# Hybrid decoder step on one core: four weight slots for the experts where there were six

## The chip, the cores and the metric

One program on one core of a Trainium2 chip. The metric is the device time of one execution in microseconds (us), median of several runs. TensorE is the matmul engine, VectorE (DVE), ScalarE (ACT) and GpSimd (POOL) do the rest; SyncE (SP) issues most DMAs, and GpSimd issues the indirect ones. All DMAs of the core share 16 DMA engines.

## What is computed

One layer of a decoder trunk for 1024 prompt tokens and 8 sample tokens, width 1024, in float32: token mixing (a short convolution and gated linear attention side by side), cross-attention into 256 memory tokens, then a mixture of experts. Each token goes to one of 4 groups, and inside it to 2 of 4 experts:

```python
hid = jax.nn.silu(jnp.einsum('nd,edf->nef', xt, w_gate)) * jnp.einsum('nd,edf->nef', xt, w_up)
hid = hid * combine.astype(hid.dtype)[..., None]        # zero but for a token's two experts
y = jnp.einsum('nef,efd->nd', hid, w_down)
```

There are 16 experts; each has w_gate and w_up (1024 x 256) and w_down (256 x 1024), three times 1 MiB. A final RMSNorm follows.

## The kernel before

The change lies in the last stage, the experts. Up to there (some 820 us) the kernel projects, mixes and attends; that part isn't touched. At its end the router's results are turned into tables: which token rows belong to which step.

The expert stage runs 20 **steps**, in four rounds of five (`MAIN = EG * (NG + 1)`). Round i handles the i-th expert of each of the 4 groups. Steps 0, 1, 3 and 4 of a round take one expert each with up to 128 gathered token rows; step 2, the **shared** step, takes all four experts of the round with 32 rows each, for rows that didn't fit and for the sample tokens. An expert is known here by its place p (0 to 15) in the order of loading; p = 4i + g is the expert of group g in round i. `experts_of` gives the experts of a step, `last_step(p)` the last step that uses p: that is the shared step for the first two of a round, and steps 3 and 4 of the round for the others.

A step on TensorE is `gate_up` (L849, or L853 in the shared step), the transposes of the next step's rows (L841), `down` of the step before (L871, or L876 for the shared step), and `hid_transpose` (L860). `down(st)` increments `moe_done`; it runs in the middle of step st+1. `gate_up` is preceded by `weights_here(st)`, which waits on `wt_in` for every expert of the step.

Weights lie in `wring`, a ring of `WR` slots of 24 KiB in each partition, 3 MiB in all. It is laid over memory that the earlier stages no longer need. Slots 0 and 1 lie on the activations, slots 2 and 3 on the routing tables (`tabs`), slots 4 and 5 behind these. The experts take the slots in the order `SLOT = (0, 1, 4, 5, 2, 3)`.

SP issues the loads in order, three DMAs each, all on one queue. p=0 and 1 go out before the end of the routing; p=2 and 3 when the first gathers have landed (`sp_moe`, L707 and L708); p=4 and 5, whose slots lie on the tables, when the tables have been read, which the semaphore `l_F` says (TensorE's L832); the others when the slot's former expert has had its last step:

```python
for p in range(WR, NE):
    sp.wait_ge(s["moe_done"], last_step(p - WR) + 1)
    load_expert(sp, p)
```

GpSimd issues four or five indirect DMAs for each step (`gather_h`, `gather_x`, `scatter_acc`, `scatter_out`), up to half a megabyte each, beside the loads.

Of the kernel before, what the change touches and what calls it, by code (L numbers as in the profile page):

```python
# [14 lines left out]
F32 = mybir.dt.float32  # L15
# [8 lines left out]
P = 128  # L24


def build(nc, x_prompt, x_sample, state_conv, state_gla, cache_mem_k, cache_mem_v, mem_prompt,
# [35 lines left out]
    PAD = 1 << 14  # L63
    TOKB = 1 << 11
    assert COLS < TOKB
    WR = 6
    rows = [P] * NT + [DB]


# [84 lines left out]
    for n in range(2 * KB, at[("v", 0)]):  # L154
        order.append(("block", n))
        k, i = kinds[n]
# [97 lines left out]
    with ctx:  # L254
# [6 lines left out]
        def sem(name):  # L261
            return ctx.enter_context(nc.semaphore(name))
# [12 lines left out]
        act_at = -(-nc.sbuf_base // 32) * 32  # L275
# [11 lines left out]
        arena_at = nc.sbuf_base  # L287
# [162 lines left out]
        s = {n: sem(n) for n in names}  # L450
# [91 lines left out]

        WSZ = KB * 2 * FF + (FF // P) * D
        assert act_at % 32 == 0
        wring = nc.alloc_sbuf_tensor_at("wring", [P, WR * WSZ], F32, offset=act_at)
        o = WR * WSZ - (arena_at - act_at) // 4
        misc = nc.alloc_sbuf_tensor_at("misc", [P, tot - o], F32, offset=arena_at + 4 * o)
        def place(off, n):
            assert o <= off and off + n <= tot
            return misc[:, off - o:off - o + n]  # L550
# [8 lines left out]
        xr = [place(base["qe"] + D + i * D, D) for i in range(2)]  # L559
        fgain = place(base["qe"] + 3 * D, D)  # L560
        xg = [place(tot - (2 - i) * D, D) for i in range(2)]
        SLOT = (0, 1, 4, 5, 2, 3)

        def slot_of(p):
            return SLOT[p % WR]

# [88 lines left out]
        XT = T  # L655
        HTp = G[0][:, 1, 0:FF].rearrange("p (k n) -> p k n", k=FF // P)
        Y = G[1][:, 1:3, :]
        wt_in = [s[f"wt_in{i}"] for i in range(WR)]
        SLOT0_LOADS = len([p for p in range(NE) if slot_of(p) == 0])

        def experts_of(st):
# [4 lines left out]
        def last_step(p):  # L666

            i, g = divmod(p, NG)
            return i * (NG + 1) + max(PLACE[g], SHARED)

        def weights(p):

            wv = wring[:, slot_of(p) * WSZ:(slot_of(p) + 1) * WSZ]
            return (wv[:, 0:KB * 2 * FF].rearrange("p (a k f) -> p a k f", k=KB, a=2),
                    wv[:, KB * 2 * FF:].rearrange("p (k d) -> p k d", k=FF // P))

        def overflow_count(eng):

            eng.wait_ge(s["l_tab"], 2)
            return eng.value_load(tab_nov[0:1, 0:1], min_val=0, max_val=OVER)  # L680
# [5 lines left out]
        def all_out(eng, n):  # L686

            for b in range(2):
                eng.wait_ge(s[f"acc_out{b}"], 16 * len(range(b, n, 2)))
                eng.wait_ge(s[f"y_out{b}"], 32 * len([t for t in range(b, n, 2) if t > NG]))  # L690

        def load_expert(sp, p):

            e = p % NG * EG + p // NG
            gu, dn = weights(p)
            sem_in = wt_in[slot_of(p)]
            sp.dma_start(gu[:, 0], w_gate[0, e].rearrange("(p k) f -> p k f", p=P)).then_inc(sem_in, 16)
            sp.dma_start(gu[:, 1], w_up[0, e].rearrange("(p k) f -> p k f", p=P)).then_inc(sem_in, 16)
            sp.dma_start(dn, w_down[0, e].rearrange("(p k) d -> p k d", p=P)).then_inc(sem_in, 16)

        def sp_moe(sp):
            sp.wait_ge(s["tok_done"], 2 * TILES)
            sp.dma_start(fgain, norm_final.partition_broadcast(P)).then_inc(s["gain_in"], 16)
            for b in range(2):
                sp.wait_ge(s[f"xg_in{b}"], 16)
                sp.wait_ge(s[f"xr_in{b}"], 16)
            load_expert(sp, 2)  # L707
            load_expert(sp, 3)  # L708
            sp.wait_ge(s["l_F"], 1)
            for p in range(4, WR):  # L710
                load_expert(sp, p)
            for p in range(WR, NE):
                sp.wait_ge(s["moe_done"], last_step(p - WR) + 1)
                load_expert(sp, p)

            extra = overflow_count(sp)
            with sp.If(extra > 0):
                for c in range(OVER):
                    with sp.If(extra > c):
                        x = bass.ds(sp.value_load(tab_oid[0:1, c:c + 1], min_val=0, max_val=NE - 1), 1)  # L720
                        gu, dn = weights(0)
                        sp.wait_ge(s["moe_done"], MAIN + c)
                        sp.dma_start(gu[:, 0], w_gate[0, x].rearrange("o (p k) f -> p (o k) f", p=P)).then_inc(wt_in[0], 16)
                        sp.dma_start(gu[:, 1], w_up[0, x].rearrange("o (p k) f -> p (o k) f", p=P)).then_inc(wt_in[0], 16)
                        sp.dma_start(dn, w_down[0, x].rearrange("o (p k) d -> p (o k) d", p=P)).then_inc(wt_in[0], 16)
            all_out(sp, MAIN)
# [473 lines left out]
        def _(sp):  # L1200
# [66 lines left out]
            for what, i in order:  # L1267
# [105 lines left out]
                elif what == "gain3":  # L1373
                    sp.wait_ge(s["q_o"], DB)
                    sp.dma_start(gain, norm_ffn[0].partition_broadcast(P)).then_inc(s["gain_in"], 16)
                    load_x(norm_seq[2 * TILES])
                    load_x(norm_seq[2 * TILES + 1])
            sp_moe(sp)

            sp.wait_ge(s["cs_out"], 16 * 3)  # L1380
# [1139 lines left out]
```

## Time and profile before

| | us |
|---|---|
| median of 3 runs | 1080.21 (1079.08 to 1080.24) |
| profiled execution, its own time | 1078.44 |
| its span | 1076.6 |
| TensorE busy in it | 1026.8 (95%) |
| VectorE, ScalarE, GpSimd busy | 420.8, 365.0, 96.6 |
| stretch of the expert steps | about 828 to 1062 |

The profile is one execution on the chip, taken by the hardware. Its times are us from the start of the span. A line such as L849 is one of the kernel before; in the changed kernel the lines behind the table of semaphores move by one or two. The landing time of a DMA is counted from the start of its issuing instruction.

### The profile page before, as it was taken

To read this page: it belongs to the slowest core of one execution; us is meant where nothing else is said; L and a number is where in the kernel's file an instruction comes from. 1 tells how busy PE (TensorE), PEld (TensorE's weight loads), DVE (VectorE), ACT (ScalarE), POOL (GpSimd) and SP (SyncE) were. 2 spreads that over 40 slices of the span, in tenths; PEclk is the share of its full clock that TensorE was granted. 3 is DMA by queue.
4 is the path that set the end of the run, shared out by engine and by line. 5 is a ranking of instruction groups with operands and counts; after the bars stand their busy time and mean duration, and the time that the engine had idled before them with its cause. 6 is when DMAs were issued, how large, how long until landed. Compare 5 with 4: busy or idle time off the path is not lost.

```text
span 1076.6 us, 13922 instructions
## 1 busy us (share of the span) xinstructions
PE 1026.8 (95%) x5719; PEld 796.6 (74%) x5719; DVE 420.8 (39%) x782; ACT 365.0 (34%) x648; POOL 96.6 (9%) x108
## 2 busy tenths in 40 slices
PE   7999999999999999999999989899994999999995
PEld 6788987999999798887899878677772444454442
DVE  6833340434244527423324343433357311222223
ACT  6735331221221125312212267332222112445543
POOL 1000000000000000000000000000001223444433
PEclk9998999999999989999999989999996999999998
DMA  9661400111113126321625560643347999596821
GB/s 363 208 155 27 137 1 20 40 35 35 31 40 83 41 59 215 118 79 70 225 79 197 177 235 0 216 156 117 124 169 259 402 359 418 210 415 231 330 88 58
DMA packets 89450, 167.51 MB, mean 156 GB/s; under 512 B 20066, under 2 KB 61346, under 8 KB 82468
## 3 DMA queue, kind: packets, MB, share of 16 engines
q1 hardware_dynamic: 76420, 141.16, 37.1%
q0 software_dynamic: 12960, 25.39, 6.6%
q8 instruction: 47, 0.77, 0.3%
q14 instruction: 23, 0.19, 0.0%
HBM read 145.05 MB, written 43.29 MB: 175 GB/s over the span
## 4 chain that ended last, share of the span: by engine, by line
PE 86%; DVE 6%; ACT 5%; issue 1%; DMA 1%; POOL 0%; SPq 0%; POOLq 0%; ACTq 0%; DVEq 0%
PE G L1514 16%; PE G L1418 12%; PE G L1420 12%; PE G L1419 11%; PE G L849 10%; PE G L871 5%; PE G L853 3%; PE T L841 2%; PE T L1531 2%; PE G L876 1%; PE T L1770 1%; PE G L1501 1%; ACT arena L2109 1%; PE G L1792 1%; ACT arena L2101 1%
## 5 line engine op out<-in xcount | busy, mean ns | idle before, releaser
L1418 PE MATMUL G<-act_hi,w_hi 128*128 128x344 f32 x672 | 220.2, 328 | 1.9 <-DVE w_lo L2175 1.3
L1419 PE MATMUL G<-act_lo,w_hi 128*128 128x344 f32 x672 | 216.2, 322 | 0.0
L1420 PE MATMUL G<-act_hi,w_lo 128*128 128x344 f32 x672 | 216.1, 322 | 0.0
L1514 PE MATMUL G<-wt,act_hi 128*128 128x512 f32 x512 | 142.4, 400 | 1.0 <-ACT arena L1912 0.6
L1418 PEld LDWEIGHTS G<-act_hi,w_hi 128*128 128x128 f32 x672 | 127.9, 190 | 6.7 <-issue 4.1
L1419 PEld LDWEIGHTS G<-act_lo,w_hi 128*128 128x128 f32 x672 | 127.9, 190 | 0.0
L1420 PEld LDWEIGHTS G<-act_hi,w_lo 128*128 128x128 f32 x672 | 127.8, 190 | 0.0
L849 PE MATMUL G<-wring,misc 128*128 128x512 f32 x256 | 114.2, 599 | 2.1 <-ACT misc L916 2.1
L1514 PEld LDWEIGHTS G<-wt,act_hi 128*128 128x128 f32 x512 | 94.1, 188 | 23.7 <-issue 1.6
L743 POOL DMA_INDIRECT misc<-d_h,tidx x20 | 20.9, 1047 | 876.8 <-DMA d_x<-arena 816.2
L849 PEld LDWEIGHTS G<-wring,misc 128*128 128x128 f32 x256 | 48.2, 193 | 56.9 <-issue 56.9
L1514 PE MATMUL G<-wt,act_lo 128*128 128x512 f32 x256 | 80.3, 394 | 0.0
L2175 DVE TENSOR_TENSOR w_lo<-arena,w_hi 128x1024 fp32r<-128x1024 f32 x28 | 34.3, 1224 | 101.8 <-ACT w_hi L1855 101.8
L1933 ACT ACTIVATE arena<-arena 128x1024 f32<-128x1024 f32 (+1 forms) x27 | 28.6, 1060 | 129.1 <-DVE arena L2248 125.7
L871 PE MATMUL G<-wring,misc 128*128 128x512 f32 x128 | 57.6, 593 | 1.2 <-DVE misc L1170 1.2
L1514 PEld LDWEIGHTS G<-wt,act_lo 128*128 128x128 f32 x256 | 48.1, 188 | 11.5
L1170 DVE SCALAR_TENSOR_TENSOR misc<-G,wslot,misc 128x1024 f32<-128x1024 f32 x20 | 25.7, 1283 | 64.4 <-PE G L871 48.5
L1855 ACT CAST w_hi<-arena 128x1024 fp32r<-128x1024 f32 (+1 forms) x29 | 29.6, 1021 | 38.3 <-PE G L1420 38.3
L1891 ACT COPY arena<-G 128x1032 f32<-128x1032 f32 (+1 forms) x11 | 11.2, 1021 | 90.2 <-PE G L1420 83.9
L871 PEld LDWEIGHTS G<-wring,misc 128*128 128x128 f32 x128 | 23.2, 190 | 24.8 <-issue 23.4
L2248 DVE TENSOR_TENSOR arena<-G,arena 128x1024 f32<-128x1024 f32 (+1 forms) x18 | 21.9, 1217 | 47.2 <-PE G L1514 47.1
L2441 DVE CUSTOM_DVE_ANT_0 arena<-arena 128x256 f32<-128x256 f32 x64 | 27.2, 425 | 24.0 <-DMA arena<-d_q 21.9
(373 smaller groups left out, 1448.9 us busy)
## 6 DMA issues: line engine op xcount, KB each, us to landing
wring<-in_w_gate_dram SPq DMA_DIRECT2D x16, 1024.0 KB, 11.4
wring<-in_w_up_dram SPq DMA_DIRECT2D x16, 1024.0 KB, 13.6
wring<-in_w_down_dram SPq DMA_DIRECT2D x16, 1024.0 KB, 16.9
arena<-in_w_in_dram SPq DMA_DIRECT2D x24, 512.0 KB, 3.9
arena<-in_x_prompt_dram SPq DMA_DIRECT2D x16, 512.0 KB, 7.2
d_x<-arena SPq DMA_DIRECT2D x16, 512.0 KB
arena<-in_cache_mem_k_dram SPq DMA_DIRECT2D x8, 1024.0 KB, 5.6
arena<-in_w_k_dram SPq DMA_DIRECT2D x8, 512.0 KB, 6.3
```

The lines of the kernel that those rows point to most:

```text
L849: ins = pe.matmul(GU[b], hT[b][:, k, :], weights(ps[0])[0][:, :, k, :], start=(k == 0), stop=(k == KB - 1))
L853: ins = pe.matmul(GU[b][r], hT[b][:, k, r], weights(p)[0][:, :, k, :], start=(k == 0), stop=(k == KB - 1))
L871: ins = pe.matmul(Y[:, c, :], hidT[b][:, k, :], weights(ps[0])[1][:, k, c * 512:(c + 1) * 512], start=(k == 0), stop=(k == FF // P - 1))
L1170: v.scalar_tensor_tensor(acc[b].rearrange("p (a n) -> p a n", a=2), Y, wslot[:, st:st + 1], xr[b].rearrange("p (a n) -> p a n", a=2), ALU. ...
L1418: pe.matmul(out, a_hi, b_hi, start=first, stop=False)
L1419: pe.matmul(out, a_hi, b_lo, start=False, stop=False)
L1420: return pe.matmul(out, a_lo, b_hi, start=False, stop=last)
L1514: ins = pe.matmul(OUT[t % 2][0:r, c, :], a[:, k, c0:c0 + r], wt[:, j + half, c * 512:(c + 1) * 512], start=(k == 0 and half == 0 and a is ...
L1855: act.copy(w_hi[:, nth[n] % 2, :, 0:width], raw[:, raw_slot(n), :, 0:width]).then_inc(s["hi_done"], 1)
L1933: link(act.activation(hb[j % 2][0:r, :], x_at(j)[0:r, :], ACT.Square, accum_out=ssum[0:r, j, 0:1]))
L2175: v.tensor_tensor(w_lo[:, nth[n] % 2, :, 0:width], raw[:, raw_slot(n), :, 0:width], w_hi[:, nth[n] % 2, :, 0:width], ALU.subtract).then_in ...
L2441: ins = v.tensor_tensor_reduce(out=kprod, in0=keys[i % 2][:, j // MB, m, :], in1=qb[h % 2][:, b * DH:(b + 1) * DH], scale=1.0, scalar=0.0, ...
```

## The change

The ring is worked with four slots instead of six: 0, 1, 4 and 5. The two slots on the routing tables aren't used. The allocation keeps its size and place.

```diff
-    WR = 6
+    WR = 4
+    WSLOTS = 6
...
-        wring = nc.alloc_sbuf_tensor_at("wring", [P, WR * WSZ], F32, offset=act_at)
-        o = WR * WSZ - (arena_at - act_at) // 4
+        wring = nc.alloc_sbuf_tensor_at("wring", [P, WSLOTS * WSZ], F32, offset=act_at)
+        o = WSLOTS * WSZ - (arena_at - act_at) // 4
...
-        SLOT = (0, 1, 4, 5, 2, 3)
+        SLOT = (0, 1, 4, 5)
...
-        wt_in = [s[f"wt_in{i}"] for i in range(WR)]
+        wt_in = [s[f"wt_in{i}"] for i in range(WSLOTS)]
...
             load_expert(sp, 2)
             load_expert(sp, 3)
-            sp.wait_ge(s["l_F"], 1)
-            for p in range(4, WR):
-                load_expert(sp, p)
             for p in range(WR, NE):
                 sp.wait_ge(s["moe_done"], last_step(p - WR) + 1)
                 load_expert(sp, p)
```

With `WR` = 4 the loop at the end runs from p=4, and p waits for the last step of p-4 where it waited for that of p-6.

On SP's queue, after the loads of p=2 and p=3, there stand before the loads of p=4 (behind the wait on l_F) and p=5, and then the first one behind a wait on `moe_done`, p=6:

```order
L697 DMA wring<-in_w_gate_dram 128x2048 [waits l_F]
L698 DMA wring<-in_w_up_dram 128x2048
L699 DMA wring<-in_w_down_dram 128x2048
L697 DMA wring<-in_w_gate_dram 128x2048
L698 DMA wring<-in_w_up_dram 128x2048
L699 DMA wring<-in_w_down_dram 128x2048
L697 DMA wring<-in_w_gate_dram 128x2048 [waits moe_done]
```

Now, in the same place (lines move by one):

```order
L698 DMA wring<-in_w_gate_dram 128x2048 [waits moe_done]
L699 DMA wring<-in_w_up_dram 128x2048
L700 DMA wring<-in_w_down_dram 128x2048
L698 DMA wring<-in_w_gate_dram 128x2048 [waits moe_done]
L699 DMA wring<-in_w_up_dram 128x2048
L700 DMA wring<-in_w_down_dram 128x2048
L698 DMA wring<-in_w_gate_dram 128x2048 [waits moe_done]
```

The wait on l_F is gone, and p=4 and p=5 wait on `moe_done` (for step 2, both), as p=6 and p=7 did before; the rest of the queue is the same but for the values waited for.

On TensorE, from gate-up of step 6 to gate-up of the shared step 7, before (`wt_in` names the slot; hT_rdy, xg_in, y_rdy, hidT_rdy and hid_done are the step's own copies and gathers):

```order
L849 MATMUL G<-wring,misc 128x512 [waits hT_rdy,wt_in3]
L849 MATMUL G<-wring,misc 128x512 x7
L841 MATMUL T<-ident,misc 128x128 [waits hT_rdy,xg_in1]
L841 MATMUL T<-ident,misc 128x128 x7
L871 MATMUL G<-wring,misc 128x512 [waits y_rdy,hidT_rdy]
L871 MATMUL G<-wring,misc 128x512 x3
L860 MATMUL G<-ident,misc 128x128 [waits hid_done]
L860 MATMUL G<-ident,misc 128x128
L853 MATMUL G<-wring,misc 32x512 [waits wt_in1,wt_in0,hT_rdy,wt_in3,wt_in2]
L853 MATMUL G<-wring,misc 32x512 x31
```

And now:

```order
L847 MATMUL G<-wring,misc 128x512 [waits hT_rdy,wt_in1]
L847 MATMUL G<-wring,misc 128x512 x7
L839 MATMUL T<-ident,misc 128x128 [waits hT_rdy,xg_in1]
L839 MATMUL T<-ident,misc 128x128 x7
L869 MATMUL G<-wring,misc 128x512 [waits y_rdy,hidT_rdy]
L869 MATMUL G<-wring,misc 128x512 x3
L858 MATMUL G<-ident,misc 128x128 [waits hid_done]
L858 MATMUL G<-ident,misc 128x128
L851 MATMUL G<-wring,misc 32x512 [waits wt_in5,wt_in4,hT_rdy,wt_in1,wt_in0]
L851 MATMUL G<-wring,misc 32x512 x31
```

No instruction moves; the slots that are waited for are others: p=5 is in slot 1 (before 3), and the round's four experts are in slots 0, 1, 4, 5 (before 2, 3, 0, 1).

## Rows read from the trace of the kernel before

**Rows 1.** The page: busy time of each engine, and shares of the chain that ended last

```profile
PE 1026.8 (95%) x5719; PEld 796.6 (74%) x5719; DVE 420.8 (39%) x782; ACT 365.0 (34%) x648; POOL 96.6 (9%) x108
...
PE 86%; DVE 6%; ACT 5%; issue 1%; DMA 1%; POOL 0%; SPq 0%; POOLq 0%; ACTq 0%; DVEq 0%
```

**Rows 2.** All waits of TensorE from 833 to 1060: total us, times, longest

```profile
PE G L849 <- ACT misc L916: 0.9, 1, 0.9
```

**Rows 3.** Timeline of TensorE, gate-up of steps 0, 5, 6, 7, 12, 17: start, length

```profile
828.69 8.60 PE L849 MATMUL G<-wring,misc 128*128 128x512 f32 x16 [1.19 <-ACT misc L916]
...
888.61 7.03 PE L849 MATMUL G<-wring,misc 128*128 128x512 f32 x16
...
900.02 7.03 PE L849 MATMUL G<-wring,misc 128*128 128x512 f32 x16
...
911.52 7.07 PE L853 MATMUL G<-wring,misc 128*32 128x512 f32 x64
...
969.26 7.07 PE L853 MATMUL G<-wring,misc 128*32 128x512 f32 x64
...
1027.00 7.07 PE L853 MATMUL G<-wring,misc 128*32 128x512 f32 x64
```

**Rows 4.** Timeline of SP's queue: first DMA of the loads p=4, 6, 8, 9

```profile
848.87 0.33 SPq L697 DMA_DIRECT2D wring<-in_w_gate_dram  x1
...
876.98 0.33 SPq L697 DMA_DIRECT2D wring<-in_w_gate_dram  x1
...
888.58 0.33 SPq L697 DMA_DIRECT2D wring<-in_w_gate_dram  x1
...
899.99 0.33 SPq L697 DMA_DIRECT2D wring<-in_w_gate_dram  x1
```

**Rows 5.** Line 699 (w_down) in six windows: issue times, then min/median/max to landing

```profile
L699 SPq DMA_DIRECT2D wring<-in_w_down_dram x2: 432/459/486, 834.4 to 836.1; - x2
...
DMA to landing us min/median/max: 9.0/13.1/17.1
...
L699 SPq DMA_DIRECT2D wring<-in_w_down_dram x2: 432/455/478, 877.9 to 880.0; - x2
...
DMA to landing us min/median/max: 10.9/14.5/18.1
...
L699 SPq DMA_DIRECT2D wring<-in_w_down_dram x1: 461/461/461, 889.5 to 889.5; - x1
...
DMA to landing us min/median/max: 17.8/17.8/17.8
...
L699 SPq DMA_DIRECT2D wring<-in_w_down_dram x1: 482/482/482, 900.9 to 900.9; - x1
...
DMA to landing us min/median/max: 17.4/17.4/17.4
...
L699 SPq DMA_DIRECT2D wring<-in_w_down_dram x1: 437/437/437, 958.6 to 958.6; - x1
...
DMA to landing us min/median/max: 16.6/16.6/16.6
...
L699 SPq DMA_DIRECT2D wring<-in_w_down_dram x2: 432/528/623, 993.3 to 995.0; - x2
...
DMA to landing us min/median/max: 11.8/15.5/19.2
```

**Rows 6.** Stretches: length, TensorE busy (count), granted clock, DMA share, GB/s

```profile
879.00:918.00 39.00, 39.00 (x163) 1.00 1.01 411
...
937.00:975.00 38.00, 38.00 (x154) 1.00 1.02 415
```

**Rows 7.** Timeline of TensorE: two equal blocks of the cross-attention

```profile
626.28 3.62 PE L1770 MATMUL G<-arena 128*128 128x256 f32 x16
632.70 1.09 PE L1781 MATMUL G<-ident,arena 128*128 128x128 f32 x8 [2.79 <-ACT arena L2109]
633.62 5.31 PE L1770 MATMUL T<-arena 128*128 128x256 f32 x16
```

**Rows 8.** A stretch of the linear attention, columns as in rows 6

```profile
376.00:390.00 14.00, 12.52 (x91) 0.63 0.28 76
```

## The prediction

> **What bounds the kernel now.** I began with the page's shares and its chain of waits: TensorE is busy for 1026.8 of 1076.6 us and holds 86% of the chain that ended last [rows 1]. An average says little about one stage, so next came TensorE's own waits from 833 to 1060 us, where the 20 expert steps lie. It has one, of 0.9 us, on a copy of ScalarE [rows 2]. No expert step of the kernel before waits for weights: TensorE alone sets the pace of this stage, and whatever makes it wait is added to the time in full.
>
> Then its timeline [rows 3], to see when each expert must be there. An expert is named here by its place p in the order of loading, 0 to 15. Steps 0, 1, 3 and 4 of a round use one expert each; step 2 uses all four of the round and can't begin before the last of them has landed. Gate-up begins at 888.61 us in step 5 (needs p=4), at 900.02 in step 6 (p=5) and at 911.52 in step 7 (p=4 to 7). The shared steps of the two later rounds begin at 969.26 and 1027.00, so a round takes 57.7 us.
>
> The DMA queue's issues [rows 4] and the landings of the third DMA of a load, w_down [rows 5], give the supply. Before, p=4 and p=5 go out at 848.87, as soon as the tables are read. Then SP waits for a slot: 876.98 (p=6, 7, when shared step 2 has ended), 888.58 (p=8, after step 3), 899.99 (p=9, after step 4). From 879 to 918 the 16 DMA engines are full, at 411 GB/s, and from 937 to 975 again, at 415 [rows 6]. So the loads of a round queue behind each other; they don't run side by side.
>
> **The change, part by part.** Taken out are SP's wait on l_F and the two loads behind it, 848.87 onward. All 16 experts are still loaded, 50.3 MB as before. The size of the ring's allocation, and every address behind it, stays. No instruction of TensorE, VectorE, ScalarE or GpSimd is added or removed. What moves is the expert that an issue is for: the load that waits for step 2 is now p=4 and 5 (before p=6 and 7), that for step 3 is p=6 (before p=8), that for step 4 is p=7 (before p=9). The four issue times stay, since they hang on steps 2 to 4, which still have their experts early. So the landings of before can be read as the landings of after, two places lower:
>
> - The pair's first load (w_down issued 877.9, landing 10.9 later) lands at 888.8 [rows 5]. It becomes p=4, needed at 888.61: 0.2 us late.
> - The second (880.0 + 18.1) lands at 898.1. It becomes p=5, needed at 900.02: 1.9 us early.
> - The third (889.5 + 17.8) lands at 907.3, becomes p=6, needed at 911.52: 4.2 us early.
> - The fourth (900.9 + 17.4) lands at 918.3, becomes p=7, needed at 911.52: **6.8 us late**.
>
> In-order TensorE stands still there: with step 7's gate-up are queued its transposes, the down product of step 6 and all later work. Nothing covers it. The 0.2 us of p=4 isn't added, because step 7 starts with the landing of p=7, and this is set by the queue in front of it, not by its issue: bytes from 879 to 918 are 39 x 411 = 16.0 MB, 12.6 of them the four experts and 3.4 the gathers and scatters of the steps.
>
> After the wait all times slide by the same amount, and the next round meets the same pattern. Round three: the load that lands last was issued at 958.6 and took 16.6, so 975.2 [rows 5], against a need at 969.26: 5.9 us. Round four has only two loads before, so its wait isn't in the trace; their second lands 20.9 us after the first one's w_down issue (993.3 to 1014.2), against 20.2 us in round two (877.9 to 898.1). I take the mean of the two rounds, 6.4. Bounds of one wait: 5 (DMA engines less busy when the pair goes out, since p=4 and p=5 no longer run from 849 to 874) and 7.5 (round two with round four's slower pair). Sum: 6.8 + 5.9 + 6.4 = **19.1 us**, from 15 to 22.5.
>
> Second term, the clock. Three other places show what such a wait does. At 626.28 a block of 16 attention matmuls takes 3.62 us; the same block at 633.62, begun just after TensorE had been idle 2.79 us, takes 5.31 [rows 7], 1.7 more. Gate-up of step 0, which follows the long idle of the routing, takes 8.60 against 7.03 us [rows 3], 1.6 more. The third is longer: from 376 to 390 the granted clock is 0.63 on average [rows 8], so it stood at the lower level (1.2 of 2.4 GHz) for 0.37 / 0.5 x 14 = 10.4 us, which costs 5.2. A wait of 6 us is longer than the 2.79, so I expect a fall in each of the three. I take 1.6 each, from the row of the same code, **4.8 us** together; bounds 0 (clock kept) and 5.2 each.
>
> Cost of the removed things: SP's two waits and six issues lie on a queue that nobody waits for at that time, so nothing. Gain from quieter DMA engines between 849 and 874: TensorE waits for no DMA there [rows 2], so nothing.
>
> Sum: 19.1 + 4.8 = 23.9 us. The profiled execution took 1078.44 us by its own clock (span 1076.6), so 1102.3 for it; the median of the runs shown is 1.8 above it, at 1080.21, and I predict 1104.
>
> A rule of the Trainium skill would speak otherwise. The page "DMA: Bandwidth & Descriptors", section "Anatomy of one DMA", fits one DMA as 2.0 us and its bytes at 436 GB/s (for DMAs issued by GpSimd; these are SP's). By it three megabytes take an estimated 9.2 us, and a load issued at 899.99 would be there by 909.2, in time for 911.52; the sum would be nearly nothing. The trace agrees for a load that finds the queue empty, 9.0 us from its last issue [rows 5], and not for the fourth of a round, 17.4.
>
> **The rivals.**
>
> A. *No wait: each load has the DMA engines to itself.* What would have to be so: the queue is empty when p=7 goes out. The load issued into an empty queue (w_down at 834.4) landed 9.0 us later, some 9.9 after its first DMA; from 899.99 that is 909.9, 1.6 before the need. Left would be the 0.2 us of p=4 three times, with a little from slower pairs: 1081, within 0.2%. The deciding point is the landing of p=6 in front of it, 907.3 in the trace, 7.3 us after p=7's issue. For A this would have to lie before 901.6. Against it: 12.6 MB in the 34.5 us from 876.98 to 911.52 are 365 GB/s of weights alone, with 3 MB of gathers beside them, and 411 is all that the engines gave. Chance 3 in 100. Nothing in the trace makes the change a gain: a time more than 0.2% faster would need a wait of before that goes, and there is none. I leave 1 in 100 to what I can't see.
>
> B. *The clock stays low for longer.* If each wait costs what the stretch from 376 to 390 did, the second term is 3 x 5.2 = 15.6 and the time 1080.2 + 19.1 + 15.6 = 1115. For it: the shared step, which comes first after the wait, is made of matmuls that use 32 columns of weights each, and the trace has no row of those at the lower clock. Against it: the other two places. Chance 12 in 100.
>
> C. *The lighter queue helps.* With p=4 and 5 gone from 849 to 874, gathers are done sooner and each round's loads land 1.5 us earlier: 3 x 4.9, and a clock that falls so late in the wait that it costs nothing: 1095. Chance 8 in 100.
>
> D. *Gathers crowd in.* TensorE stands, but GpSimd goes on and issues gathers and scatters early, beside the last load. One more gather of half a megabyte at 411 GB/s is 1.3 us per round, two are 2.6: 1108 to 1112. Against it: gathers wait for buffers that only TensorE's steps free. Chance 6 in 100.
>
> **How the numbers follow.** Forecast as worked out (15 to 22.5 for the waits, 1 to 2.4 per fall of the clock): 1098 to 1110, chance 70 in 100. With C below (down to 1095), D inside or just above, and most of B above, the range 1097 to 1114 leaves about 2 in 10 out: A, most of C, the larger half of B. Within 0.2% means 1078.1 to 1082.4, about what a measurement of this kernel can tell from no change; only A is there. Slower has 96 in 100, same 3, faster 1.
>
> **What would show it.** Right: in the changed kernel TensorE waits for the load of w_down before the gate-up of steps 7, 12 and 17, 5 to 7.5 us each, and at most 1 us before steps 5, 10 and 15; the last load of each round lands some 41 us after the first issue of its pair; the granted clock shows a low stretch at the start of each of these shared steps and gate-up there takes more than 7.07 us; everything before 876 us is as it was. Wrong: a wait before steps 6, 11, 16 as long as the others (the pair slower than read), no low clock after waits of 6 us (then 1099), or three waits under 3 us, which would mean that the engines had room that the rows don't show.

## The result, and the profile after

The changed kernel takes 1107.51 us, the median of four runs from 1105.35 to 1109.86; the kernel before took 1080.22 beside it. The ratio is 1.0255 (95% interval 1.0243 to 1.0268): 27.3 us slower, where 23.8 were forecast (1104) in a range from 1097 to 1114. The profiled execution took 1109.86 us by its own clock, 31.4 more than that of before.

The page of the changed kernel, with the shares and the chain that answer to [rows 1]:

```profile
PE 1035.9 (93%) x5719; PEld 799.1 (72%) x5719; DVE 420.9 (38%) x782; ACT 365.0 (33%) x648; POOL 96.5 (9%) x108
...
PE 78%; DMA 10%; DVE 5%; ACT 5%; issue 2%; SPq 0%; POOL 0%; POOLq 0%; ACTq 0%; DVEq 0%
```

The same instructions were run. TensorE's share of the chain fell from 86% to 78%, and DMA, 1% before, is 10%. TensorE's busy time rose by 9.1 us: it not only waited, it also ran slower for a while.

All its waits from 833 to 1095 us (engine, line, releaser: total us, times, longest), against the single one of [rows 2]:

```profile
PE G L851 <- DMA wring<-in_w_down_dram: 18.9, 3, 6.6
PE G L847 <- DMA wring<-in_w_down_dram: 1.8, 1, 1.8
PE G L869 <- DVE misc L1168: 1.2, 1, 1.2
PE G L847 <- ACT misc L914: 0.9, 1, 0.9
```

Three waits for w_down before a shared step (L851), and one before a single-expert step (L847). The other two are there in the kernel before too, the longer one at the end of the stage, behind the window of [rows 2].

TensorE's timeline (start, length, what; in brackets the idle time ahead and its releaser): gate-up of steps 5, 6, 7, then of the shared steps 12 and 17, against [rows 3]:

```profile
892.49 7.13 PE L847 MATMUL G<-wring,misc 128*128 128x512 f32 x16 [1.80 <-DMA wring<-in_w_down_dram]
...
904.00 7.03 PE L847 MATMUL G<-wring,misc 128*128 128x512 f32 x16
...
921.86 9.65 PE L851 MATMUL G<-wring,misc 128*32 128x512 f32 x64 [6.28 <-DMA wring<-in_w_down_dram]
...
988.54 8.74 PE L851 MATMUL G<-wring,misc 128*32 128x512 f32 x64 [6.04 <-DMA wring<-in_w_down_dram]
...
1055.02 9.63 PE L851 MATMUL G<-wring,misc 128*32 128x512 f32 x64 [6.60 <-DMA wring<-in_w_down_dram]
```

Each shared step of the later rounds starts some 6 us late, and its gate-up then takes 8.7 to 9.7 us, where it took 7.07.

The loads of w_down in round two (issue time, then time to landing), the first and the fourth of the round, against [rows 5]:

```profile
L700 SPq DMA_DIRECT2D wring<-in_w_down_dram x1: 432/432/432, 880.0 to 880.0; - x1
...
DMA to landing us min/median/max: 12.4/12.4/12.4
...
L700 SPq DMA_DIRECT2D wring<-in_w_down_dram x1: 432/432/432, 904.9 to 904.9; - x1
...
DMA to landing us min/median/max: 16.8/16.8/16.8
```

p=4 lands at 892.4 and frees step 5, p=7 at 921.7 and frees step 7. Timeline of SP's queue, the first DMA of these two loads, against [rows 4]:

```profile
878.88 0.33 SPq L698 DMA_DIRECT2D wring<-in_w_gate_dram  x1
...
903.96 0.33 SPq L698 DMA_DIRECT2D wring<-in_w_gate_dram  x1
```

Stretches of the changed kernel (length, TensorE busy and count, granted clock, DMA share, GB/s), against [rows 6, 8]:

```profile
849.00:875.00 26.00, 26.00 (x139) 1.00 0.47 163
880.00:922.00 42.00, 33.92 (x105) 0.98 0.97 394
919.00:922.00 3.00, 0.14 (x4) 0.71 0.66 260
922.00:925.00 3.00, 3.00 (x16) 0.50 0.25 84
925.00:928.00 3.00, 3.00 (x24) 0.65 0.02 0
928.00:931.00 3.00, 3.00 (x36) 1.00 0.00 0
```

The DMA engines have little to do from 849 to 875, where p=4 and p=5 used to come in, and are full from 880 to 922. The clock falls while TensorE idles (0.71 on average from 919 to 922). When step 7 starts it is at its lower level, 0.50, and it is back at 1.00 by 928.

**The sum of after**, from starts of gate-up against the spacing of before (11.41 us to the next single step, 11.50 to the shared one): steps 5, 10 and 15 late by 2.0, 0.1 and 0.3; steps 7, 12 and 17 by a further 6.4, 6.1 and 6.7; the three gate-ups longer by 2.6, 1.7 and 2.6. That is 2.4 + 19.1 + 6.8 = 28.3 us. The rest of the 31.4 lies elsewhere: 1.9 ahead of the first shared step (it starts at 855.68 against 853.77, with gate-up of step 0 at 9.89 us against 8.60), and about 1 behind the last step. The change doesn't reach the first: over the nine traces of this document gate-up of step 0 takes 8.60 to 10.02 us, and the longest is that of a kernel with six slots. The median of the four runs is 2.4 us below the profiled one, so 28 of its own is a little more than the usual cost.

### The profile page after: what moved, and what is told of

Read it like the earlier page. It is cut to its first block, busy times and chain, and to the rows that moved or that the text cites. A ratio compares the mean times of both kernels' runs of the same rounds, so it can differ in the third digit from the quotient of the medians.

```text
span 1108.1 us, 13922 instructions
## 1 busy us (share of the span) xinstructions
PE 1035.9 (93%) x5719; PEld 799.1 (72%) x5719; DVE 420.9 (38%) x782; ACT 365.0 (33%) x648; POOL 96.5 (9%) x108
## 4 chain that ended last, share of the span: by engine, by line
PE 78%; DMA 10%; DVE 5%; ACT 5%; issue 2%; SPq 0%; POOL 0%; POOLq 0%; ACTq 0%; DVEq 0%
PE G L1512 15%; PE G L1416 11%; PE G L1418 11%; PE G L1417 11%; PE G L847 7%; DMA wring<-in_w_down_dram 7%; PE G L851 3%; PE G L869 3%; PE T L1529 2%; DMA d_h<-arena 2%; PE T L839 1%; PE G L874 1%; PE T L1768 1%; ACT arena L2107 1%; PE G L1790 1%
## 5 line engine op out<-in xcount | busy, mean ns | idle before, releaser
L847 PE MATMUL G<-wring,misc 128*128 128x512 f32 x256 | 115.8, 606 | 4.0 <-ACT misc L914 2.1
L1512 PEld LDWEIGHTS G<-wt,act_hi 128*128 128x128 f32 x512 | 94.1, 188 | 23.7 <-issue 1.6
L847 PEld LDWEIGHTS G<-wring,misc 128*128 128x128 f32 x256 | 48.6, 195 | 60.3 <-issue 57.8
L1931 ACT ACTIVATE arena<-arena 128x1024 f32<-128x1024 f32 (+1 forms) x27 | 28.6, 1060 | 129.0 <-DVE arena L2246 125.7
L851 PE MATMUL G<-wring,misc 128*32 128x512 f32 x256 | 35.1, 710 | 18.9 <-DMA wring<-in_w_down_dram 18.9
L869 PEld LDWEIGHTS G<-wring,misc 128*128 128x128 f32 x128 | 23.2, 190 | 24.8 <-issue 23.4
L1108 DVE TENSOR_TENSOR misc<-G,misc 128x256 f32<-128x256 f32 x20 | 8.5, 424 | 85.2 <-ACT misc L918 85.2
```

The source lines that it names most:

```text
L847: ins = pe.matmul(GU[b], hT[b][:, k, :], weights(ps[0])[0][:, :, k, :], start=(k == 0), stop=(k == KB - 1))
L851: ins = pe.matmul(GU[b][r], hT[b][:, k, r], weights(p)[0][:, :, k, :], start=(k == 0), stop=(k == KB - 1))
L869: ins = pe.matmul(Y[:, c, :], hidT[b][:, k, :], weights(ps[0])[1][:, k, c * 512:(c + 1) * 512], start=(k == 0), stop=(k == FF // P - 1))
L1512: ins = pe.matmul(OUT[t % 2][0:r, c, :], a[:, k, c0:c0 + r], wt[:, j + half, c * 512:(c + 1) * 512], start=(k == 0 and half == 0 and a is ...
L1931: link(act.activation(hb[j % 2][0:r, :], x_at(j)[0:r, :], ACT.Square, accum_out=ssum[0:r, j, 0:1]))
```

## The experiments

Theory Q: a round's loads queue behind one another on the DMA engines; the last is late by what still lies in front of it, and after the wait TensorE runs for a while at the lower clock. Rivals: the number of slots as such, the time from issue to landing (17 us) as a price of its own, too little bandwidth altogether, and something other than the clock behind the long gate-up. All diffs but that of the held-back pair are against the changed kernel; `...` marks lines left out. Where `load_expert` has a third argument, `("gu",)` stands for w_gate and w_up alone, `("dn",)` for w_down alone.

**Five slots.**

```diff
-    WR = 4
+    WR = 5
...
-        SLOT = (0, 1, 4, 5)
+        SLOT = (0, 1, 4, 5, 2)
...
             load_expert(sp, 3)
+            sp.wait_ge(s["l_F"], 1)
+            load_expert(sp, 4)
```

> One slot given up instead of two: five slots (0, 1, 4, 5, 2), p=4 loaded behind the wait on l_F as before, the others when the slot's former expert is done. Theory Q (the DMA queue empties at some 411 GB/s, and an expert is late by what still lies in front of it at its need): a round's shared step now waits for the third of the four queued loads, which landed 4.2 us before the need of the shared step in the kernel before (907.3 against 911.52) and 3 us before it in the next round; no wait of TensorE for weights, no fall of the clock, 1080 us, the same as six slots. Rival N (the loss goes by the number of slots, half of it for each): 1093 to 1094 us.

1080.26 us against 1080.1, ratio 0.9998 (0.9988 to 1.0008). No wait for weights is left; TensorE's waits from 833 to 1060 with five slots:

```profile
PE G L849 <- ACT misc L916: 0.9, 1, 0.9
```

The first of the two slots costs nothing, the second 27 us. The loss doesn't go by the number of slots.

**The fourth expert's gate and up 12 us earlier.**

```diff
             for p in range(WR, NE):
+                if p % NG == NG - 1:
+                    sp.wait_ge(s["gu_done"], last_step(p - WR) + 1)
+                    load_expert(sp, p, ("gu",))
+                    sp.wait_ge(s["moe_done"], last_step(p - WR) + 1)
+                    load_expert(sp, p, ("dn",))
+                    continue
                 sp.wait_ge(s["moe_done"], last_step(p - WR) + 1)
                 load_expert(sp, p)
```

> Four slots as in the changed kernel, but the fourth expert of a round (p=7, 11, 15) has its w_gate and w_up issued as soon as the last gate-up that reads the slot is done, behind the loads of the third expert: some 11 us earlier than now, two thirds of its bytes. Its w_down stays where it is. Theory Q (what lies in the queue in front of it sets the landing): the queue is full all that time, the last load lands as late as now, 918 to 922 on the clock of the changed kernel, waits of 5 to 7 us before steps 7, 12 and 17 stay, 1104 to 1108 us. Rival L (a load takes its 17 us from its issue, so an earlier issue is an earlier landing): the waits go, and 1081 to 1087 us come out.

1107.46 us, ratio 1.0248 (1.0231 to 1.0265), as the changed kernel, and the same waits before the shared steps:

```profile
PE G L859 <- DMA wring<-in_w_down_dram: 18.9, 3, 6.4
PE G L855 <- DMA wring<-in_w_down_dram: 2.2, 2, 1.8
```

The w_up of p=7 in this run, issue and landing:

```profile
L700 SPq DMA_DIRECT2D wring<-in_w_up_dram x1: 432/432/432, 891.4 to 891.4; - x1
...
DMA to landing us min/median/max: 23.7/23.7/23.7
```

It lands at 915.1. In the changed kernel it was issued at 904.3 and took 12.5, so 916.8: an issue 13 us earlier brought the landing 1.7 forward, and 1 of that is the whole stage lying 1 us earlier here. It took 23.7 us where it had taken 12.5, so the time to landing is no price of its own; it is the queue. One gap is left in this run: w_down, the last of the load, was issued as late as in the changed kernel (902.9), and by rival L too it would have landed late, so the waits alone don't decide.

**All of a round at once: six slots, p=4 and p=5 held back** (against the kernel before).

```diff
             sp.wait_ge(s["l_F"], 1)
+            sp.wait_ge(s["moe_done"], SHARED + 1)
             for p in range(4, WR):
                 load_expert(sp, p)
```

> Six slots as before, but the loads of p=4 and p=5 are held back until shared step 2 has ended, as in the changed kernel. Slots for p=6 and p=7 are free then too, so four loads go out together at some 877 us, p=7 23 us earlier than in the changed kernel. Only the first of the three rounds is touched; later ones have six slots' lead. Theory Q: p=7 lands when four loads and the gathers are through, at 914 to 918 for a need at 911.5, so one wait of 3 to 7 us in step 7 and one fall of the clock worth 1.7 to 2.6: 1085 to 1089 us. Rival L (a load takes 17 us from its issue): p=7 is there by 900, only the 0.2 to 2 us of p=4 are left, 1080 to 1082 us.

1091.1 us, ratio 1.0103 (1.0086 to 1.0121). It closes the gap: here every DMA of p=7 is issued by 885.8, 19 us ahead of the changed kernel. The w_down of p=7, and TensorE's waits:

```profile
L699 SPq DMA_DIRECT2D wring<-in_w_down_dram x1: 3607/3607/3607, 885.8 to 885.8; - x1
...
DMA to landing us min/median/max: 34.4/34.4/34.4
```

```profile
PE G L854 <- DMA wring<-in_w_down_dram: 6.3, 1, 6.3
PE G L850 <- DMA wring<-in_w_down_dram: 1.7, 1, 1.7
```

It lands at 920.2 after 34.4 us instead of 16.8, and step 7 waits as long as in the changed kernel. The landing of the fourth load, counted from the first issue of the pair, is the same in three runs that issue its w_down at 904.9 (changed kernel), 902.9 (fourth early) and 885.8 (here): 42.8, 42.6 and 42.5 us. So an earlier slot for p=7 isn't what lacks in that round; the 12.6 MB that begin at 877 weren't there by 912 even with every issue early. The time lies 2 us above the range I gave, since p=4 was late by 1.8 us here too, and I had put it at 0.2 to 2 but left it out of the sum; 1.8, 6.3 and a gate-up of 9.79 against 7.07 us make 10.9 of the 11.0.

**One DMA less in the queue.** The third expert of a round is loaded without its w_down.

```diff
                 sp.wait_ge(s["moe_done"], last_step(p - WR) + 1)
-                load_expert(sp, p)
+                load_expert(sp, p, ("gu",) if p % NG == 2 else ("gu", "dn"))
...
-                    pe.wait_ge(wt_in[slot_of(p)], 48 * (p // WR + 1))
+                    pe.wait_ge(wt_in[slot_of(p)], 48 + (32 if p % NG == 2 else 48) * (p // WR))
```

The second change lets TensorE's wait for such an expert count two DMAs in place of three.

> The changed kernel with one of the twelve DMAs of a round left out in the three later rounds: the w_down of the third expert (p=6, 10, 14) isn't loaded, its slot keeps that of the expert before, so these experts' outputs are wrong. The queue in front of the fourth expert is 1.05 MB shorter, its issue stays. Theory Q (the wait is what lies in the queue): at some 411 GB/s the last load lands 2.5 us earlier in each round, waits of 3.5 to 4.1 us in place of 6.0 to 6.6, the clock still falls; 1099 to 1101 us. Rival L (the landing hangs on the issue of the fourth expert): waits and time as in the changed kernel, 1105 to 1109 us.

1098.95 us, just under the range of theory Q; ratio to the kernel before 1.0185 (1.0168 to 1.0202), where the changed kernel has 1.0255. Gate-up of steps 7, 12 and 17:

```profile
917.17 9.47 PE L853 MATMUL G<-wring,misc 128*32 128x512 f32 x64 [4.01 <-DMA wring<-in_w_down_dram]
...
980.71 8.43 PE L853 MATMUL G<-wring,misc 128*32 128x512 f32 x64 [3.23 <-DMA wring<-in_w_down_dram]
...
1043.94 8.77 PE L853 MATMUL G<-wring,misc 128*32 128x512 f32 x64 [2.91 <-DMA wring<-in_w_down_dram]
```

The waits before the shared steps fell from 18.9 to 10.2 us in all, 2.9 on average for each of the three megabytes taken away (2.3, 2.8 and 3.7), where 2.5 were forecast; the issue of the fourth expert stayed where the steps put it. The gate-ups are still 1.4 to 2.4 us longer than 7.07, 5.5 in all against 6.8: waits of 2.9 to 4.0 us cost nearly as much by the clock here as waits of 6.0 to 6.6 did.

**Every load in two parts.** The slot's gate and up halves are free when the last gate-up that reads them is done, some 16 us ahead of the down half.

```diff
-            for p in range(WR, NE):
-                sp.wait_ge(s["moe_done"], last_step(p - WR) + 1)
-                load_expert(sp, p)
+            def gate_part(p):
+                sp.wait_ge(s["gu_done"], last_step(p - WR) + 1)
+                load_expert(sp, p, ("gu",))
+
+            def down_part(p):
+                sp.wait_ge(s["moe_done"], last_step(p - WR) + 1)
+                load_expert(sp, p, ("dn",))
+
+            for p in range(WR, NE, NG):
+                gate_part(p)
+                gate_part(p + 1)
+                gate_part(p + 2)
+                down_part(p)
+                down_part(p + 1)
+                gate_part(p + 3)
+                down_part(p + 2)
+                down_part(p + 3)
```

> Four slots, every load issued in two parts: w_gate and w_up of p when the last gate-up that reads the slot is done, w_down when the last down product is done. The first four megabytes of a round go out some 16 us earlier than in the changed kernel, into an empty queue. Theory Q: a round's 12.6 MB and the gathers need some 39 us of the round's 57.7; begun 16 us earlier they are all there before their steps; no wait for weights, no fall of the clock, 1080 to 1081 us with four slots. Rival B (the bytes of a round don't fit beside the gathers whenever they start): waits of several us stay and the time lies above 1090 us.

1079.91 us, ratio to the kernel before 1.0001 (0.9991 to 1.0010), with the same four slots as the changed kernel, so neither their number nor their place costs anything by itself. No wait for weights; TensorE's waits from 833 to 1060, and the stretch that was full (columns as above):

```profile
PE G L863 <- ACT misc L930: 0.9, 1, 0.9
```

```profile
877.00:919.00 42.00, 42.00 (x176) 1.00 0.82 321
```

The same stretch of the kernel with five slots:

```profile
877.00:919.00 42.00, 42.00 (x173) 1.00 0.99 401
```

The engines are busy for 0.82 of the stretch against 0.99, as part of the round's bytes have moved ahead of 877. The bandwidth is enough for a round; what the changed kernel lacks is an early start of its loads.

**TensorE kept busy while it waits.**

```diff
+    FILL = 12
...
             def weights_here(st):
+                if st % (NG + 1) == SHARED and st > SHARED:
+                    p = experts_of(st)[0]
+                    pe.wait_ge(s["hT_rdy"], st + 1)
+                    pe.wait_ge(wt_in[slot_of(p)], 48 * (p // WR + 1))
+                    for i in range(FILL):
+                        pe.matmul(GU[st % 2], hT[st % 2][:, i % KB, :], weights(p)[0][:, :, i % KB, :], start=True, stop=True)
                 for p in experts_of(st):
```

> The changed kernel, and before the shared steps 7, 12 and 17 TensorE first runs 12 matmuls of 128x512 that nobody reads (5.2 us, into the accumulator that the step's gate-up then overwrites, with the weights of the round's first expert), while it would wait for the round's last load. They fit in the waits of 6.0 to 6.6 us. Theory C (the long gate-up after the wait, 8.7 to 9.7 against 7.07 us, is the lower clock that follows an idle TensorE): no fall of the granted clock, gate-up takes 7.07 us in all three, 6.8 us less than the changed kernel, 1100 to 1102 us; the weights land as before. Rival P (gate-up is slow because the weights have just arrived, or because the 16 DMA engines write beside it): it stays at 8.7 to 9.7 and the time stays at 1105 to 1109 us, or rises if the 12 matmuls hold the step up.

1115.33 us, ratio 1.0342 (1.0324 to 1.0361), above both ranges; of the forecasts only the last clause, that the matmuls may hold the step up, came true. The reason is a mistake of mine: the rows that I had read as one matmul of 0.44 us are half a matmul each (the 8 matmuls of a single-expert gate-up stand as x16). The 12 ran 10.5 us, 4 past the landing:

```profile
915.61 10.46 PE L885 MATMUL G<-wring,misc 128*128 128x512 f32 x24
926.00 7.07 PE L852 MATMUL G<-wring,misc 128*32 128x512 f32 x64
```

Gate-up took 7.07 us all the same, so the clock part holds. Six of them (FILL = 6) fit:

> As the run with 12 idle-time matmuls, but with 6: there each of them took 0.87 us (10.47 us for the 12, listed as 24 records), twice what was reckoned, so they ran 4 us past the landing of the weights. Six take 5.2 us and end about a microsecond before the landing. Theory C (the second term of the loss is the lower clock that an idle TensorE is given): TensorE's waits before steps 7, 12 and 17 shrink to some 1 us each, their ends stay where they were, gate-up takes 7.07 us in all three, and 6 to 7 us of the changed kernel's 27 come back: 1100 to 1102 us. Rival P (the clock's rows are beside the point, the step is late by the landing alone): 1105 to 1109 us.

1101.12 us, 6.4 below the changed kernel; ratio to the kernel before 1.0205 (1.0185 to 1.0225). Steps 7, 12 and 17:

```profile
912.97 5.32 PE L885 MATMUL G<-wring,misc 128*128 128x512 f32 x12
919.72 7.07 PE L852 MATMUL G<-wring,misc 128*32 128x512 f32 x64 [1.44 <-DMA wring<-in_w_down_dram]
...
983.61 7.07 PE L852 MATMUL G<-wring,misc 128*32 128x512 f32 x64 [0.77 <-DMA wring<-in_w_down_dram]
...
1047.40 7.07 PE L852 MATMUL G<-wring,misc 128*32 128x512 f32 x64 [0.82 <-DMA wring<-in_w_down_dram]
```

The stretch around step 7 (columns as above: the granted clock is 0.80 in the one and 1.00 in the other), first in the changed kernel, then here:

```profile
915.00:932.00 17.00, 10.72 (x72) 0.80 0.39 155
```

```profile
915.00:932.00 17.00, 15.56 (x92) 1.00 0.42 154
```

By the starts of gate-up the three steps are late by 18.7 us in all, against 19.1 in the changed kernel, and gate-up is back at 7.07 us. So the gate-ups are what came back, 6.8 us in the profiled runs; the 6.4 between the medians agrees, though it can hold a little of p=4 too, which was late by only 0.2 us here. The weights are just as fresh here, and the DMA engines as busy around step 7 (0.42 against 0.39), so what lengthens gate-up is the clock after an idle TensorE. The Trainium skill describes the same in "TensorE: Matmul & The Clock Gate", section "HAM oscillation — how this bites in real kernels": a wait for a DMA between bursts of matmuls brings the lower clock back each time. The trace agrees, 0.50 in the first 3 us of step 7 after 6.3 us of idling, and 1.7 to 2.6 us lost each time.

No version came out faster than the kernel before. There TensorE waits for no weights, so better loading has nothing to give it.

## Why the prediction was right, point by point

- **What the change moves.** Right but for one issue. The pair goes out behind step 2 (878.88), the third behind step 3, the fourth behind step 4, and the landings of before served for the experts two places on. "The four issue times stay" fails for the fourth: `down` of step 4 runs in the middle of step 5, and step 5 waits for p=4. With p=4 late the fourth went out 25.1 us after the pair (903.96) where it had been 23.0. No cost of that shows, since with the pair held back the same load was issued far earlier and landed no sooner. The fourth came 42.8 us after the pair's issue in round two and 40.7 and 41.4 in the later ones; before, 41.4 and 40.5.
- **The waits of the shared steps, 19.1 us.** Measured 19.1 by the starts of gate-up: 6.4, 6.1 and 6.7 against 6.8, 5.9 and 6.4. The agreement is partly luck, see the next point.
- **The 0.2 us of p=4 that "isn't added".** Mis-sized. In round two p=4 came 2.0 us late in the profiled run: its w_down took 12.4 us where the row of before had 10.9. So the sign "at most 1 us before steps 5, 10 and 15" failed for step 5 (1.8). The argument was that p=7 sets the start of step 7 in any case; but the fourth load landed 1.4 us later too, so the delay in front of step 7 didn't shrink by the 2 us. The wait before step 5 was 1.8 and 1.7 us in the kernels with the fourth early and with the held-back pair, 1.1 with 12 idle-time matmuls, 0.2 with six, and none with one DMA less. What makes the first load of that round slow in some executions stays open; rounds three and four of the changed kernel have it at 10.9 and 11.0, and it isn't how busy the DMA engines are before it: their share is 0.47, 0.25 and 0.32 ahead of the three rounds, and ahead of round two it is 0.49 in the run with six idle-time matmuls and 0.96 in the kernel before, where w_down took 10.9 both times.
- **The clock, 4.8 us.** Right in kind, low in size: 6.8, with 2.6 in two of three rounds, above the 2.4 a fall that the narrower forecast allowed without a row behind it. I took 1.6 from gate-up of step 0 in one trace, 8.60 us, and this is the shortest of the nine traces (up to 10.02); one row was too few. The bound of 5.2, rival B, wasn't approached, 2.7 is the most in any run; its doubt about the shared step's narrow matmuls is settled at 8.4 to 9.8 us against 7.07.
- **What was put at nothing.** Right: no gain from quieter DMA engines between 849 and 875 (163 GB/s against 390), no cost at the queue; from the first shared step to step 4 it is 23.4 us before and after.
- **Rival A, no wait,** would have needed p=6 ashore within 1.6 us of p=7's issue; it landed 6.5 us after it (w_down at 891.4 and 19.1 more, so 910.5, against 903.96). The run with the pair held back shows that even with all loads issued at once p=7 lands at 920. By the rule of the Trainium skill weighed there (page "DMA: Bandwidth & Descriptors", section "Anatomy of one DMA") three megabytes take an estimated 9.2 us from their issue. The trace agrees with it for an empty queue only: w_down landed 9.0 us after its issue there, and 16.8 as the last of round two.
- **Rivals C and D** didn't happen: the loads came no earlier (42.8, 40.7 and 41.4 us), and the shared steps of rounds three and four were only 0.2 and 0.3 us later than read, where one more gather was priced at 1.3.

The medians differ by 27.3 us, 3.5 more than forecast; the two terms that were sized too low, the clock (by 2.0) and the single steps (by 2.4), cover that, both as read from the profiled run, which is 2.4 us slower than the median.

## What to carry to other kernels

How many buffers a prefetch needs is read from three times: when a slot comes free, what lies in the queue in front of its load then, and when the data is needed; a w_down took 9 us from its issue in an empty queue and 34 in a full one. Where the landings of before are in the trace and the loads still go out at the same steps, a change of the ring's depth renames them, and the new waits can be read off row by row, as here to within a microsecond or two. Check each issue for a wait that the change itself brings in front of it. Before memory is given to more slots, look whether the slot can be freed in parts: gate and up halves released after gate-up made four slots as good as six here.

## What the runs showed that I had not expected

With four loads issued at once (p=4 and p=5 held back), SP's instructions themselves grew long. Timeline of SP's queue (start, length):

```profile
882.60 0.51 SPq L699 DMA_DIRECT2D wring<-in_w_down_dram  x1
...
883.66 2.12 SPq L698 DMA_DIRECT2D wring<-in_w_up_dram  x1
885.83 3.61 SPq L699 DMA_DIRECT2D wring<-in_w_down_dram  x1
889.48 2.69 SPq L697 DMA_DIRECT2D wring<-in_w_gate_dram  x1
```

In the changed kernel the issue of a weight load takes 0.33 to 1.30 us; here, from the eleventh DMA of the four loads on, it took 2.1 to 3.6 us, and one of p=9 5.21. Each issue begins as the one before it ends (885.78 and 885.83); what that would cost a store or a small load behind them wasn't run, and why the issues grow long stays open.

The changed kernel's four runs lie 4.5 us apart, ten runs with four slots loaded in two parts 2.4. That isn't shown to be the waits: 19 runs of the kernel before lie 4.2 us apart, and the four with six idle-time matmuls, where the profiled run has no long gate-up, 5.2. What does differ from one profiled run to the next is gate-up after a wait (8.4 to 9.8 us) and whether p=4 is late.
